# Four raw weight slots, one mixing buffer and token sums on GpSimd in a two-block layer kernel

**Profile.** The page is one execution under the profiler, slowest core; times in us unless marked ns, Lnnn a source line. Parts: engine busy times, 40 slices in busy tenths (PEclk is TensorE's granted clock), DMA queues, the critical chain, the costliest instruction groups (busy, mean ns, idle before and its releaser), DMA issues.

```text
span 2046.8 us, 28523 instructions
## 1 busy us (share of the span) xinstructions
PE 1994.1 (97%) x11269; PEld 1743.9 (85%) x11269; DVE 1581.4 (77%) x2080; ACT 1078.4 (53%) x1485; POOL 16.8 (1%) x23
## 2 busy tenths in 40 slices
PE   7999999899999999999989999999999999999998
PEld 7999988787878787787868889888888888888887
DVE  6999977869687787978788766566577888888764
ACT  6767564655454554545465455456444445454543
POOL 0000002000000000000000000000000000000000
PEclk9999999899999999999999999999999999999999
DMA  8665573475664747566457556657656454545572
GB/s 292 187 183 167 177 256 118 157 238 178 202 199 155 228 138 226 178 197 209 158 175 221 181 188 195 194 163 249 191 182 196 152 167 142 179 151 178 173 264 86
DMA packets 305638, 382.19 MB, mean 187 GB/s; under 512 B 11673, under 2 KB 237241, under 8 KB 303968
## 3 DMA queue, kind: packets, MB, share of 16 engines
q1 hardware_dynamic: 305360, 380.30, 58.3%
q10 hardware_dynamic: 144, 0.07, 0.0%
HBM read 376.12 MB, written 4.19 MB: 186 GB/s over the span
## 4 chain that ended last, share of the span: by engine, by line
PE 87%; DVE 9%; issue 2%; DMA 1%; ACT 1%; SPq 0%; POOL 0%; ACTq 0%; POOLq 0%; DVEq 0%
PE job_banks L629 31%; PE job_banks L632 16%; PE job_banks L715 8%; PE job_banks L716 8%; PE job_banks L717 8%; DVE weights_low L1509 5%; PE job_banks L601 3%; PE job_banks L600 3%; PE job_banks L602 3%; PE aux_banks L920 2%; PE aux_banks L777 1%; DVE act_b L1533 1%; DMA raw_weights<-in_w_down 1%; DVE scratch L1490 1%; DMA resid<-in_x 1%
## 5 line engine op out<-in xcount | busy, mean ns | idle before, releaser
L1509 DVE TENSOR_TENSOR weights_low<-raw_weights,weights_high 128x1024 fp32r<-128x1024 f32 (+1 forms) x696 | 816.7, 1199 | 323.5 <-ACT weights_high L991 321.8
L991 ACT ACTIVATE weights_high<-raw_weights 128x1024 fp32r<-128x1024 f32 (+1 forms) x696 | 708.2, 1036 | 491.9 <-PE job_banks L632 202.2
L629 PE MATMUL job_banks<-act_a,weights_high 128*128 128x512 f32 (+1 forms) x2000 | 591.2, 381 | 5.7 <-DVE value L1526 2.7
L632 PEld LDWEIGHTS job_banks<-act_a,weights_low 128*128 128x128 f32 x1880 | 348.3, 188 | 76.1
L632 PE MATMUL job_banks<-act_a,weights_low 128*128 128x256 f32 (+1 forms) x1880 | 369.1, 278 | 0.0
L629 PE MATMUL job_banks<-act_b,weights_high 128*128 128x512 f32 x1024 | 326.9, 400 | 0.0
L629 PEld LDWEIGHTS job_banks<-act_a,weights_high 128*128 128x128 f32 x2000 | 303.5, 190 | 7.4 <-DVE weights_low L1509 2.9
L632 PEld LDWEIGHTS job_banks<-act_b,weights_low 128*128 128x128 f32 x1024 | 192.3, 188 | 45.2
L715 PE MATMUL job_banks<-weights_high,act_b 128*128 128x512 f32 x480 | 190.8, 398 | 18.9 <-DVE wide_rows L1873 18.9
L632 PE MATMUL job_banks<-act_b,weights_low 128*128 128x256 f32 x1024 | 201.6, 278 | 0.0
L716 PE MATMUL job_banks<-weights_low,act_b 128*128 128x512 f32 x480 | 189.0, 394 | 0.0
(11 more groups left out here) (190 smaller groups left out, 2396.0 us busy)
## 6 DMA issues: line engine op xcount, KB each, us to landing
raw_weights<-in_w_up SPq DMA_DIRECT2D x128, 512.0 KB, 5.3
raw_weights<-in_w_down SPq DMA_DIRECT2D x128, 512.0 KB, 4.7
raw_weights<-in_w_in_b SPq DMA_DIRECT2D x128, 512.0 KB, 4.3
raw_weights<-in_w_in SPq DMA_DIRECT2D x80, 512.0 KB, 3.7
raw_weights<-in_w_in_a SPq DMA_DIRECT2D x64, 512.0 KB, 5.2
raw_weights<-in_w_out SPq DMA_DIRECT2D x32, 512.0 KB, 4.8
raw_weights<-in_w_out_a SPq DMA_DIRECT2D x32, 512.0 KB, 4.4
raw_weights<-in_w_v SPq DMA_DIRECT2D x32, 512.0 KB, 4.4
```

Of the source, the lines that this page charges most:

```text
L629: made = e.matmul(o_both, wh[:, k, f * P:(f + 1) * P], rhs, start=opens, stop=False)
L632: made = e.matmul(o[:, 0, low_toks], wl[:, k, f * P:(f + 1) * P], x[:, first + kt, 0, low_toks], start=False, stop=kt == job.tiles - 1)
L991: e.activation(high[:, s, 0:width], source_of(n), ACT.Copy).then_inc(*high_done.inc(n))
L1509: e.tensor_tensor(low[:, s, 0:width], source_of(n), high[:, s, 0:width].bitcast(F32), ALU.subtract).then_inc(*low_done.inc(n))
```

**Old kernel.**

- median of 3 runs: 2050.06 us (2048.6 to 2053.06)
- profiled execution: 2048.6 us, its span 2046.8 us
- TensorE (PE) busy: 1994.1 us, 97%
- VectorE (DVE) busy: 1581.4 us, 77%
- ScalarE (ACT) busy: 1078.4 us, 53%
- GpSimd (POOL) busy: 16.8 us, 1%
- weights and other data read from HBM: 376.12 MB

**Computes.**

```python
# first block: gated-convolution mixer, then an MLP (D = 2048, 256 tokens, all float32)
        o = jnp.einsum("bse,ed->bsd", mixed, w_out[l])
        h = h + rms_norm(o, mix_post_gain[l])

        m = rms_norm(h, mlp_pre_gain[l])
        z = jnp.square(jax.nn.relu(jnp.einsum("bsd,df->bsf", m, w_up[l])))
        z = jnp.einsum("bsf,fd->bsd", z, w_down[l])
        h = h + rms_norm(z, mlp_post_gain[l])
...
# second block: a pooling layer, then dilated window attention, on the same tokens
            hdn = rmsnorm(x, norm_a[i])
            proj = hdn @ w_in_a[i]
...
    return rmsnorm(x, norm_f)
```

**Change tried.** The raw slots go from 6 to 4, and the constant FIRST_LOADS (4) goes, with RAW_SLOTS in its place in the loads and parts at the start. The mixed weights get a buffer of their own with one pair in it, in place of two in the scratch tile, and a pair is mixed just ahead of the low part of its first unit, not one pair earlier. The row loads of mlp_post and norm_a, which share the scratch tile, move from the last super to the first. sums_over_tokens moves from VectorE to GpSimd, for all 32 up jobs. In take_seven the finished parts are taken after the parts of unit n + 8 are made, not ahead of them; the sums' split moves from unit 3 to unit 1 of the seven-product stage and from unit 2 to unit 1 of the next up job. In the transition ahead of the first up job one more piece of the second token half is multiplied by its gain on GpSimd, and one unit fewer is begun on the first token half. The diff, without the places where only FIRST_LOADS becomes RAW_SLOTS:

```diff
--- before.py
+++ after.py
@@ -37,8 +37,7 @@
 LAST_PAIR_ORDER = (INNER, OUTER, OWN, CORNER)
 
 UNIT = 1024
-RAW_SLOTS = 6
-FIRST_LOADS = 4
+RAW_SLOTS = 4
 SPLIT_SLOTS = 8
 NARROW = 256
 WIDE = 512
@@ -48,7 +47,7 @@
 PIECES = [slice(c, c + WIDE) for c in range(0, D, WIDE)]
 EARLY = 3
 LATE = 1
-BEGUN = {"up": ((0, 1, 2), (3, 4)), "pool": ((0, 4, 1, 2), (3,))}
+BEGUN = {"up": ((0, 1, 2), (3,)), "pool": ((0, 4, 1, 2), (3,))}
 TURNS_OF_KEYS = ((0, 4), (0, 7), (1, 0), (1, 1))
 MASKED = -1e30
 TAPS_OUT = 15
@@ -198,9 +197,9 @@
         soft = sb("soft", [P, HALVES, 4])
         inv_square = sb("inverse_mean_square", [P, HALVES])
         inv_root = sb("inverse_mean_square_by_root", [P, HALVES])
+        mixed = sb("mixed_weights", [P, 2, UNIT])
         token_sums = sb("token_sums", [P, 4, P])
         scratch = sb("scratch", [P, 4096 + P])
-        mixed = scratch[:, 0:4 * UNIT].rearrange("p (b a n) -> p b a n", b=2, a=2)
         partial = sb("partial", [P, 2, BANK])
         value = sb("value", [P, 2, BANK])
         banks = ctx.enter_context(nc.psum_tensor("job_banks", [P, 4, BANK], F32))
@@ -322,7 +321,6 @@
             job.direct = True
 
         units, raws, read_until, read_from = [], [], {}, {}
-        mix_ahead_of, mix_buffer = {}, {}
         in_bank = [None] * 6
         turns = 0
         for n, job in enumerate(order):
@@ -334,9 +332,6 @@
                 if kind == OWN:
                     read_until[r] = n
                 if job in seven:
-                    if r not in mix_buffer:
-                        mix_buffer[r] = len(mix_buffer) % 2
-                        mix_ahead_of[n - len(PAIR_ORDER)] = r
                     read_from.setdefault(r + 1, n)
                     if kind == CORNER:
                         read_until[r + 1] = n
@@ -454,7 +449,7 @@
                 return raw[:, r % RAW_SLOTS, :]
             if kind == CORNER:
                 return raw[:, (r + 1) % RAW_SLOTS, WIDE:]
-            return mixed[:, mix_buffer[r], 0 if kind == OUTER else 1, :]
+            return mixed[:, 0 if kind == OUTER else 1, :]
 
         def part_of(job):
             return partial[:, job.pair, :].rearrange("p (f n) -> p f n", f=2)
@@ -531,15 +526,14 @@
             load_row(1, "mlp_pre", t["mlp_pre_gain"][0])
             through(proj[-1])
             through(up[0][1])
+            e.wait_ge(*taken.at((proj[-1].id, 1)))
+            load_row(0, "mlp_post", t["mlp_post_gain"][0])
+            e.wait_ge(*row_gained.at(("up", 1, 3)))
+            load_row(1, "norm_a", t["norm_a_2"][0])
             through(up[1][-1])
             for dst, src in ((rope[:, :, :], t["c_rope"]), (masks[:, :, :], t["c_masks"]),
                              (counts[:, :, :], t["c_counts"])):
                 e.dma_start(dst, src).then_inc(*const_ready.inc("consts", by=16))
-            loads(seven[-1].last + 4)
-            e.wait_ge(*low_done.at(seven[-1].last))
-            load_row(0, "mlp_post", t["mlp_post_gain"][0])
-            loads(down[-1][-1].last)
-            load_row(1, "norm_a", t["norm_a_2"][0])
             through(grp[0][-1])
             e.wait_ge(*x_low.at(("pooled", N_POOL - 1)))
             for i, src in enumerate((t["norm_kv_2"], t["norm_b_2"][0])):
@@ -768,7 +762,7 @@
                     yield
                 n = wide_rows[:, half, :]
                 for c in range(len(PIECES)):
-                    by_pool = name == "up" and (half == 0 or c > 1)
+                    by_pool = name == "up" and (half, c) != (1, 0)
                     e.wait_ge(*(row_gained if by_pool else row_scaled).at((name, half, c)))
                     if before is not None:
                         x_there((*before, c))
@@ -1212,19 +1206,19 @@
             def units_after_up(s, c, job):
                 for n in range(job.at, job.last + 1):
                     freed(n)
-                    if n == job.at + 2:
+                    if n == job.at + 1:
                         split_sums(s, c)
 
             def take_seven(s):
                 job = seven[s]
                 for n in range(job.at, job.last + 1):
+                    freed(n)
+                    if n == job.at + 1:
+                        split_sums(s, len(up[s]) - 1)
                     for part in parts_ended_by(job, n) if s == 0 else ():
                         bank, dst = sums_of_seven(job)[part]
                         e.wait_ge(*unit_used.at(n))
                         e.activation(dst, banks[:, bank, :], ACT.Copy).then_inc(*kept.inc((job.id, part)))
-                    freed(n)
-                    if n == job.at + 3:
-                        split_sums(s, len(up[s]) - 1)
                 if s == SUPERS - 1:
                     e.wait_ge(*unit_used.at(job.last))
                     e.wait_ge(*x_low.at(("z_sums", s, len(up[s]) - 1)))
@@ -1483,8 +1477,8 @@
             def mix_weights(r):
                 a, b = r % RAW_SLOTS, (r + 1) % RAW_SLOTS
                 lower_left, lower_right = raw[:, a, WIDE:], raw[:, b, WIDE:]
-                outer = mixed[:, mix_buffer[r], 0, :].rearrange("p (a n) -> p a n", a=2)
-                inner = mixed[:, mix_buffer[r], 1, :].rearrange("p (a n) -> p a n", a=2)
+                outer = mixed[:, 0, :].rearrange("p (a n) -> p a n", a=2)
+                inner = mixed[:, 1, :].rearrange("p (a n) -> p a n", a=2)
                 e.wait_ge(*raw_ready[a].at(r))
                 e.wait_ge(*raw_ready[b].at(r + 1))
                 e.tensor_tensor(outer, raw[:, b, :].rearrange("p (a n) -> p a n", a=2), raw[:, a:b + 1, 0:WIDE],
@@ -1501,9 +1495,9 @@
                 while lows_made <= min(upto, total - 1):
                     n, s = lows_made, lows_made % SPLIT_SLOTS
                     kind, r = units[n]
-                    if n in mix_ahead_of:
+                    if r + 1 in read_from and read_from[r] == read_from[r + 1] == n:
                         e.wait_ge(*low_done.at(n - 1))
-                        mix_weights(mix_ahead_of[n])
+                        mix_weights(r)
                     width = WIDE if kind == CORNER else UNIT
                     e.wait_ge(*high_done.at(n))
                     e.tensor_tensor(low[:, s, 0:width], source_of(n), high[:, s, 0:width].bitcast(F32),
@@ -1767,7 +1761,7 @@
                 n, h, cols = wide_rows[:, half, :], resid[:, half, :], PIECES[c]
                 e.scalar_tensor_tensor(h[:, cols], n[:, cols], rstd[:, half:half + 1], h[:, cols],
                                        ALU.mult, ALU.add).then_inc(*residual_added.inc(("up", half, c)))
-                if half == 1 and c < 2:
+                if half == 1 and c == 0:
                     e.wait_ge(*residual_added.at(("up", half, c)))
                     e.tensor_tensor(n[:, cols], h[:, cols], rows[1][:, cols], ALU.mult).then_inc(
                         *row_scaled.inc(("up", half, c)))
@@ -1776,11 +1770,9 @@
             for c in range(len(PIECES)):
                 next_rows(0, c)
             lows(after)
-            turned_piece("up", 0, 0)
-            turned_piece("up", 0, 1)
+            for c in range(len(PIECES)):
+                turned_piece("up", 0, c)
             lows(after + 1)
-            turned_piece("up", 0, 2)
-            turned_piece("up", 0, 3)
             post_norm(1)
             next_rows(1, 0)
             next_rows(1, 1)
@@ -1793,19 +1785,6 @@
             lows(after + 3)
             turned_piece("up", 1, 3)
 
-            def sums_over_tokens(s, c, z):
-                x11, x21, x12, x22 = (z[:, f, half * P:(half + 1) * P] for f in range(2) for half in BOTH)
-                s1, s2, s3, s4 = (token_sums[:, i, :] for i in range(4))
-                e.wait_ge(*product.at(("z", s, c)))
-                if s or c:
-                    e.wait_ge(*x_low.at(("z_sums", s, c - 1) if c else ("z_sums", s - 1, len(up[s]) - 1)))
-                e.tensor_tensor(s1, x21, x22, ALU.add).then_inc(*sums_made.inc(("first", s, c)))
-                e.tensor_tensor(s3, x11, x21, ALU.subtract).then_inc(*sums_made.inc(("third", s, c)))
-                e.wait_ge(*sums_made.at(("first", s, c)))
-                e.tensor_tensor(s2, s1, x11, ALU.subtract).then_inc(*sums_made.inc(("second", s, c)))
-                e.wait_ge(*sums_made.at(("second", s, c)))
-                e.tensor_tensor(s4, x12, s2, ALU.subtract).then_inc(*sums_made.inc((s, c)))
-
             def split_sums(s, c):
                 k = Z_TILES + 2 * c
                 split(("z_sums", s, c), "b", slice(k, k + 2), BOTH,
@@ -1817,7 +1796,7 @@
                 v = value_of(job)
                 e.wait_ge(*gathered.at((job.id, 0)))
                 e.scalar_tensor_tensor(v, v, 0.0, v, ALU.max, ALU.mult).then_inc(*product.inc(("z", s, c)))
-                sums_over_tokens(s, c, v)
+                e.wait_ge(*product.at(("z", s, c)))
                 split(("z", s, c), "b", slice(k, k + 2), BOTH, v)
                 value_free[job.pair] = (x_low, ("z_sums", s, c))
 
@@ -1895,7 +1874,6 @@
```

(30 more changed lines are left out.)

**Forecast.** VectorE was taken to bound the seven-product stage: about +7.4 us a super, 59 us for eight, the transition adding 1 or 2 and the post gain row returning 2 or 3; predicted 2104 us, range 2066 to 2128.

**Effect.** The kernel now needs 3.5% more time.

The changed kernel takes 2122.17 us (2121.69 to 2126.13) against 2050.88 us of the kernel before in the same comparison: a ratio of 1.0352, 95% interval 1.0334 to 1.0370, so 71 us slower. Its profiled execution has a span of 2119.5 us, 72.7 us more than before.

The account below looks back on a forecast made before the run.

Parts of the forecast that it names:

- 59 us for the supers: MLP, eight supers: the mixing, copy wait, later take with four slots, and token sums make about +7.4 us each.
- VectorE is the limit of the seven-product stage: Seven-product stage: VectorE runs without a gap to the take; TensorE waits 2.7 us at seven supers, 18.9 us in all.
- Mixing of a weight pair inside the stage: Seven-product stage: one more mixing falls inside, +2.6 us a super; VectorE's wait for ScalarE's copy adds +1.1 us.
- Later take and four raw slots: End of the seven-product stage: take follows one more low part, whose loads wait for freed slots; +4 us a super.
- The token sums made on GpSimd: Up jobs: sums leave VectorE, about 0.9 us a job, mostly filling a wait for ScalarE's copy; -0.3 us a super.
- Transition ahead of the first up job: Middle transition: one piece more on GpSimd and one begun unit less add 1 or 2 us.
- The earlier post gain row: Last super: loading the post gain row earlier returns 2 or 3 us.
- The other outcome that was weighed: Seven-product stage: VectorE enters earlier, loads land early, 18.9 us of waits halve, ending at 2041 us; chance of faster 0.07.

**Why the prediction held, and what its sum missed.**

The change made the kernel 71 us slower, 2122 us against 2051, because in the MLP's seven-product stage it lengthened the way of VectorE and ScalarE from the last up job to the take of the inner sum, the addition that frees the bank for which TensorE waits. Of the loss, the late mixing makes 17.6 us (measured alone), two raw slots fewer 32.6 us on top of it, and the take behind the parts of unit n + 8 16.7 us (measured alone). These three together took 2119.4 us; the sums on GpSimd, the row loads and the transition add nothing that the intervals show.

The time lies in the predicted range, 2066 to 2128 us, 18 us above the 2104 us named as likeliest. The forecast's own terms, 59 us for the supers, 1 or 2 us more and 2 or 3 us less, come to about 2108 us, so its likeliest time was not quite its sum. Point by point:

- *VectorE is the limit of the seven-product stage, and TensorE waits there.* Right. TensorE's waits in these stages went from 18.9 to 70.8 us, while the up jobs kept 44.6 us a middle super. Only in the first super it is ScalarE that makes the take (7.0 us of the 70.8).
- *Mixing of a weight pair inside the stage, +2.6 us a super, and a wait for ScalarE's copy of it, +1.1 us.* The mechanism and the size for one super were right: VectorE stands 1.12 us behind the mixing, and a middle super grew by 3.3 us with the late mixing alone. For eight supers the 30 us were too many, 17.6 measured: the first super gave time back (its up jobs fell from 51.6 to 47.2 us), since a mixing a pair ahead held VectorE there for 5.9 us for a load still on its way. The prediction had not looked at what the early mixing cost.
- *Later take and four raw slots, +4 us a super.* Right in kind, too small: with 32.6 us for the slots and 16.7 us for the take the two make 49.3 us, 6.2 us a super.
- *The token sums made on GpSimd, -0.3 us.* Nothing was gained, a ratio of 0.9998 (0.9989 to 1.0007) with this part alone. In the job that was read, the time that VectorE saved went into 0.77 us of standing for ScalarE's copy and into slower operations beside GpSimd.
- *Transition ahead of the first up job, +1 or 2 us.* TensorE's waits at the transposes there went from 0.3 to 1.6 us. It can't be told apart in the times.
- *The earlier post gain row returns 2 or 3 us.* TensorE's wait at the start of the pooling layer fell from 5.7 to 1.0 us, but it fell to 0.5 us as well with the late take alone, the row loads left where they were, and to about 1 us in the changed kernel with the take put back ahead. So the late take is one thing that shrinks it, and not the only one. The late mixing, the late mixing with four slots and the sums on GpSimd left it at 4.9 to 5.9 us; no run moved the row loads alone.
- *The other outcome that was weighed: VectorE, relieved of the sums, enters the stage earlier, the loads land early and the waits shrink, 2041 us.* It did not come about: with the sums alone on GpSimd the wait for the take was 19.6 us against 18.9.

The step that failed is the size of the +4 us for the later take and the four slots, and with it the work behind the take, for which the sum had no term. The middle six supers show it, cut at the first product of the down jobs, which the take releases (means in us; "to the take" starts at the first product of the stage):

| | to the take | behind it |
|---|---|---|
| kernel before | 22.0 | 22.7 |
| late mixing alone | 25.8 | 22.2 |
| late take alone | 23.2 | 24.2 |
| late mixing, four slots and late take | 30.8 | 23.7 |
| changed kernel | 31.3 | 23.7 |

To the take, the late mixing added 3.8 us, against 3.7 forecast; the slots and the late take added 5.0 us more, against 4; the rest of the change another 0.5 us, against -0.3. That is 9.4 us where 7.4 us were forecast. Behind the take 1.0 us more came on top, where the sum had nothing. So a middle super lost 10.4 us, six of them 62 us; the first lost 7.0 us and the last 3.6 us, together about 73 us, which is the 72.7 us between the spans of the two profiled executions. That the forecast came as near as it did is in part luck: for eight supers it had about 30 us for the mixing, which alone cost 17.6 us, and 32 us for the slots and the take, which cost 49.3 us, two errors that largely cancel.

What grows behind the take is slower work. In the kernel before, 2.7 us of waiting were followed by 4.35 us at a mean granted clock of 0.61 to 0.67 in three of the six middle supers, and these supers took 1.5 us longer behind the take than the three in which the clock stayed at 1.00. In the changed kernel the waits for the take were 4.8 to 7.1 us, and in all six supers the clock over the next 5 us was 0.50 to 0.70, that is at the lower of the two levels, 1.2 and 2.4 GHz, for more than half of the time. The Trainium skill, TensorE: Matmul & The Clock Gate, "What's actually happening", says that the throttled state is the default and that activity releases it. The trace agrees: in one super of the changed kernel, 3.8 us of work at 0.55 behind the wait were followed by 19.8 us of work at 1.00.

Inside the stage TensorE now also waits some 3 us for a low part. The slower clock behind that wait, 0.62 over 7.80 us, makes TensorE's busy time longer (by 27.7 us in the whole kernel, with that behind the take), but the trace does not show it on the way to the take. There VectorE stands 2.00 us for ScalarE, ScalarE 3.00 us for a load, and the queue of loads 9.8 us for a low part of VectorE that frees a raw slot. With the late mixing alone the way to the take grew by what VectorE has to do, 3.8 us, while TensorE's slower work came out of its wait for the take, which fell from 2.7 to 1.5 us. No run changed the clock alone, so what the clock cost inside the stage is read from traces and not shown by an experiment.

**What to carry to other kernels.**

Where several engines run their programs in order, count the work that one engine must do between two events on which the bottleneck depends, and the waits inside it, not its busy share: VectorE was busy for 74% of the span and still held TensorE up in every super. Work prepared ahead buys slack only where its inputs are there; here mixing ahead of its loads blocked VectorE's program for 5.9 us. Price a wait of TensorE with the slower clock that can follow it, where TensorE is the limit again: here the late take alone made the wait 1.2 us longer a super and the work behind it 1.5 us longer.

**What the runs showed of the hardware that was not expected.**

TensorE's clock fell behind single waits in stretches that were otherwise full of work: it ran the 4.35 us behind a wait of 2.71 us at a mean granted clock of 0.67, and the 7.80 us behind one of 3.20 us at 0.62. Not every such wait did it: behind three of the six waits of 2.7 us in the middle supers of the kernel before it stayed at 1.00.

GpSimd and VectorE slow each other. The four sums on GpSimd, in the trace after (start, us, idle before in brackets):

```profile
495.53 0.46 POOL L2181 TENSOR_TENSOR token_sums<-value 128x128 f32<-128x128 f32 x1 [7.99 <-DVE value L1798]
495.96 0.46 POOL L2182 TENSOR_TENSOR token_sums<-value 128x128 f32<-128x128 f32 x1
496.38 0.91 POOL L2184 TENSOR_TENSOR token_sums<-token_sums,value 128x128 f32<-128x128 f32 x1
497.37 1.32 POOL L2186 TENSOR_TENSOR token_sums<-value,token_sums 128x128 f32<-128x128 f32 x1
```

The first two took 0.46 us each while VectorE stood still nearly all the time; the next two, of the same size, took 0.91 and 1.32 us beside VectorE's split and mixing, and the mixing operations took 1.48 and 0.84 us in place of 1.22 and 0.69. It is the company and not the operation: where VectorE stood, at 376.44 us in the same trace, the fourth sum took 0.46 us as well, and the mixing behind it 1.23 us. The Trainium skill, SBUF — State Buffer, "Who interferes with whom", says that a VectorE instruction with two SBUF inputs contends with a GpSimd instruction that reads SBUF. The trace agrees: with only the sums moved to GpSimd, the mean first mixing operation took 1408 ns against 1221 ns.
